# Ranking the experts of two mixture layers by their rows and letting the smaller ones share a 128-row block by twos

**Trace summary.** How to read it: one execution, slowest core, us unless ns; L and a number is a source line. 1 busy time by engine, 2 the same in 40 slices (tenths; PEclk the granted TensorE clock), 3 DMA queues, 4 the chain that set the end, 5 groups by cost and what they waited for, 6 DMA issues and landing times. The chain is left out here.

```text
span 4968.8 us, 36691 instructions
## 1 busy us (share of the span) xinstructions
PE 3860.4 (78%) x14514; PEld 2286.2 (46%) x14514; DVE 1623.3 (33%) x3039; ACT 844.1 (17%) x1772; POOL 99.7 (2%) x108
## 2 busy tenths in 40 slices
PE   4886866766668569889559999964999956999994
PEld 2643444434554336565334444434677633444442
DVE  2241244444553214333232222224233323222222
ACT  2211111111120234352100100002223200010001
POOL 0000000000000000000010000000000001000000
PEclk9998977777779779989679999985999968999997
DMA  4112133223221200001327778742211134777773
GB/s 131 38 68 66 47 89 89 69 72 89 77 78 68 73 7 11 18 1 43 150 92 313 296 310 313 312 182 72 51 26 26 39 133 167 298 308 313 312 310 145
DMA packets 274950, 658.62 MB, mean 133 GB/s; under 512 B 36718, under 2 KB 188590, under 8 KB 258318
## 3 DMA queue, kind: packets, MB, share of 16 engines
q1 hardware_dynamic: 262030, 612.02, 34.0%
q0 software_dynamic: 12736, 44.06, 2.4%
HBM read 608.85 MB, written 46.81 MB: 132 GB/s over the span
## 5 line engine op out<-in xcount | busy, mean ns | idle before, releaser
L185 PE MATMUL PS<-W,OT 128*128 128x512 f32 x2048 | 897.6, 596 | 46.3 <-DVE OT L1808 44.7
L185 PEld LDWEIGHTS PS<-W,OT 128*128 128x128 f32 x2048 | 385.3, 191 | 518.3 <-issue 461.3
L185 PE MATMUL PS<-W,e_aT 128*128 128x512 f32 x1024 | 456.6, 599 | 43.3 <-ACT e_aT L1790 43.3
L185 PE MATMUL PS<-hT,wq 128*128 128x512 f32 x576 | 294.5, 670 | 48.0 <-DMA rot<-in_c_dil_rot 23.9
L185 PEld LDWEIGHTS PS<-W,e_aT 128*128 128x128 f32 x1024 | 189.3, 190 | 272.9 <-issue 214.3
L319 PE MATMUL PS<-ident,hrow 128*128 128x128 f32 x256 | 58.9, 413 | 275.9 <-DVE hrow L300 212.9
L185 PE MATMUL PS<-wo,hT 128*128 128x512 f32 x576 | 253.7, 603 | 11.2 <-DMA wo<-in_na_w_out 7.4
L999 PE MATMUL PS<-ones,hrow 128*128 128x1 f32 x384 | 68.4, 299 | 237.2 <-ACT mod_cols L1019 217.5
L185 PEld LDWEIGHTS PS<-hT,wq 128*128 128x128 f32 x576 | 120.9, 216 | 220.0 <-issue 167.9
L224 DVE RECIPROCAL OT<-OT 128x512 f32<-128x512 f32 x64 | 214.6, 3353 | 2.2
L224 DVE TENSOR_SCALAR OT<-OT 128x512 f32<-128x512 f32 x64 | 27.3, 427 | 525.7 <-ACT OT L1784 525.7
(11 more groups left out here) (301 smaller groups left out, 4645.3 us busy)
## 6 DMA issues: line engine op xcount, KB each, us to landing
W<-in_moe_w_gate SPq DMA_DIRECT2D x64, 2048.0 KB, 14.3
W<-in_moe_w_up SPq DMA_DIRECT2D x64, 2048.0 KB, 19.6
W<-in_moe_w_down SPq DMA_DIRECT2D x64, 2048.0 KB, 9.2
y_dram<-OT SPq DMA_DIRECT2D x64, 512.0 KB, 14.9
wq<-in_w_in_b SPq DMA_DIRECT2D x54, 512.0 KB, 6.9
OT<-in_w_ada SPq DMA_DIRECT2D x24, 1024.0 KB, 5.1
hT<-in_w_ada SPq DMA_DIRECT2D x24, 1024.0 KB, 5.2
ws<-in_na_w_in SPq DMA_DIRECT2D x24, 512.0 KB, 5.7
```

The costliest lines, as they stand in the source:

```text
L185: last = T.matmul(out_ap, a, b, start=j == 0, stop=j == n - 1)
```

**Timings so far.**

| | before |
|---|---|
| time, median of 3 | 4973.05 us (4968.77 to 4976.04) |
| the profiled execution's own time | 4970.22 us |
| its span in the trace | 4968.8 us |
| TensorE busy | 3860.4 us, 78% |
| VectorE busy | 1623.3 us, 33% |
| ScalarE busy | 844.1 us, 17% |
| moved by DMA | 658.62 MB |
| loads of expert weights | 64 each of gate, up and down, 2048 KB each |

**Reference program.**

```python
def hier_moe(h, w_rg, b_rg, w_re, b_re, w_gate, w_up, w_down):    # 32 experts in 4 groups of 8
    pg = softmax(h @ w_rg + b_rg)                       # group
    g_sel = argmax(pg); p_gsel = pg[g_sel]
    le_sel = (h @ w_re + b_re).reshape(n, 4, 8)[:, g_sel]
    top_p, top_i = top_k(softmax(le_sel), 2)
    gate_w = p_gsel * top_p / sum(top_p)
    experts = g_sel * 8 + top_i                         # two experts for each token
    ...                                                 # rows sorted by expert, in blocks of 128
    def run_block(xb, e):                               # w_gate, w_up: [32, 1024, 512]; w_down: [32, 512, 1024]
        return (silu(xb @ w_gate[e]) * (xb @ w_up[e])) @ w_down[e]
    ...
    return sum over the two experts of y[row] * gate_w
```

**Change tried.** The experts are ranked on the chip by their number of rows. Experts 0 and 1 are given the first two ranks whatever their counts, so that their weights can be loaded before the ranking is known. The first 12 (layer 0) or 8 (layer 1) in rank have a block of 128 rows each. The others share blocks by twos, 64 rows for each: 10 and 12 shared blocks, so that a layer has 22 or 20 blocks and not 32. All one-expert blocks run first, then all shared ones. In a shared block a matmul takes 64 columns of the stationary operand, and the two experts' matmuls alternate; their outputs are the lower and the upper 64 partitions of the same PSUM bank. An expert with more rows than its 64 or 128 goes on in overflow blocks. The weights go through a ring of eight 2 MB slots, six of which exist before routing; loads name their expert by a register that is read from the ranked list. The block's indices are read from the table without a copy. The zeroing at the start is replaced by one transfer behind the load of `mem`. Routing is written with fewer and wider VectorE operations, and has 32x32 comparisons for the rank.

```diff
-MAXJ = ALLT // P - 1
-NBLK = NEXP + 2 * ALLT // P - 1
-NOV = NBLK - NEXP
+HALF = 64
+NFIX = 2
+
+NWIDE = (12, 8)
+NPAIR = tuple((NEXP - n) // 2 for n in NWIDE)
+NSET = tuple(a + b for a, b in zip(NWIDE, NPAIR))
+NOV = (13, 9)
+NBLK = max(a + b for a, b in zip(NSET, NOV))
...
+    tie = np.arange(31, -1, -1, dtype=np.float32)
+    tie[:NFIX] = 1.0e5 * np.arange(NFIX, 0, -1)
+    c["rank_tie"] = np.broadcast_to(tie, (P, 32)).copy()
+    c["zero_row"] = np.zeros((1, D), np.float32)
...
-    V.memset(hrow[0][:], 0.0).then_inc(*set_up.up("zero"))
-    sp.wait_ge(set_up.at("zero"))
-    for b in range(NEXP, NBLK):
-        Y.dma_start(y_dram[b * P:(b + 1) * P, :], hrow[0][:]).then_inc(*d_zero.up(b))
...
+        Y.dma_start(y_dram[min(NSET) * P:, :], A["c_zero_row"].to_broadcast([(NBLK - min(NSET)) * P, D])).then_inc(*d_zero.up())
...
+    def in_turn(layer):
+
+        wide, pairs = NWIDE[layer], NPAIR[layer]
+        rest = [(b, (b,)) for b in range(NFIX, wide)]
+        two = [(wide + b, (wide + 2 * b, wide + 2 * b + 1)) for b in range(pairs)]
+        out_ = [(b, (b,)) for b in range(NFIX)]
+        return out_ + rest + two
...
+        loads = []
+        for t in range(nb + 1):
+            if t < nb:
+                loads += [(t, w, s) for w in range(2) for s in range(len(blocks[t][1]))]
+            if t:
+                loads += [(t - 1, 2, s) for s in range(len(blocks[t - 1][1]))]
+        place = {l: q for q, l in enumerate(loads)}
...
+            slots = [sb(st, f"slot{n}", [P, KT * DEXP]) for n in range(NS - 2)]
...
+            def load_w(q, e):
+                if q >= NS:
+                    sp.wait_ge(w_used.at(layer, q - NS))
+                Y.dma_start(slot_of(q, loads[q][1]), weights_of(loads[q][1], e)).then_inc(*d_slot[q % NS].up(layer, q))
+
+            early = range(min(NS - 2, next(q for q, (t, w, s) in enumerate(loads) if t >= NFIX)))
+            for q in early:
+                load_w(q, blocks[loads[q][0]][1][0])
+            modulated_T(layer, 1, A["norm_ffn_2"][layer], tiles, to_dram=h_dram)
+            route(layer, n_t, idx, rows, wts, n_ov, ov_e, ranked)
+            slots.append(sb(st, "slot_a", [P, KT * DEXP]))
+            slots.append(hT[:].rearrange("p k c -> p (k c)")[:, 0:KT * DEXP])
+
+            def on_sp():
+                expert = {}
+                stored = 0
+                for q in range(len(early), len(loads)):
+                    t, w, s = loads[q]
+                    rank = blocks[t][1][s]
+                    if rank < NFIX:
+                        e = rank
+                    else:
+                        if rank not in expert:
+                            expert[rank] = nc.values_load(ranked[0:1, rank:rank + 1], engines=(mybir.EngineType.SP,),
+                                                          min_val=0, max_val=NEXP - 1)
+                        e = expert[rank]
+                    if w == 2 and s == 0 and t >= 2:
+                        store(t - 2)
+                        stored = t - 1
+                    load_w(q, e)
...
+            def product(t, w, bank, lhs, steps, cols, last):
+
+                sides = len(blocks[t][1])
+                m = P // sides
+                for k in range(steps):
+                    for s in range(sides):
+                        o = T.matmul(PS[s * m:(s + 1) * m, bank, :], lhs(k)[:, s * m:(s + 1) * m],
+                                     weight(t, w, s)[:, k, cols], start=k == 0, stop=k == steps - 1)
+                        if last and k == steps - 1:
+                            if s < sides - 1:
+                                o.then_inc(*w_used.up(layer, place[t, w, s]))
+                return o
...
+                    arrived(t, w)
+                    if t >= 2:
+                        pe.wait_ge((e_gate, a_ok)[w].at(layer, t - 2))
+                    o = product(t, w, 2 + 2 * n + w, lambda k: xT[:, k, :], KT, slice(0, DEXP), True)
+                    o.then_inc(*w_used.up(layer, place[t, w, len(blocks[t][1]) - 1]))
+                    gu_mm.mark(layer, t, w)
...
-                V.tensor_copy(ic[e % 2][:], idx[:, e:e + 1]).then_inc(*ic_ok.up(layer, e))
...
+            for e in (sp, pool):
+                e.wait_ge(d_zero.at())
+            count = nc.values_load(n_ov[0:1, 0:1], min_val=0, max_val=NOV[layer])
+            for i in range(NOV[layer]):
...
+                step(V.scalar_tensor_tensor, key[:], cnt[:], 32.0, tie[:], ALU.mult, ALU.add)
+                step(V.tensor_tensor, by[:], bc(key[:].unsqueeze(1), every), bc(key[:].unsqueeze(2), every), ALU.is_gt)
+                step(V.tensor_reduce, rank[:], by[:], AX, ALU.add)
+
+                step(V.tensor_scalar, base[:], rank[:], float(wide), float(HALF), ALU.min, ALU.mult)
+                step(V.scalar_tensor_tensor, base[:], rank[:], float(HALF), base[:], ALU.mult, ALU.add)
+                step(V.tensor_scalar, cap[:], rank[:], float(wide), float(HALF), ALU.is_lt, ALU.mult)
+                step(V.tensor_scalar, cap[:], cap[:], float(HALF), None, ALU.add)
+
+                step(V.tensor_tensor, over[:], cnt[:], cap[:], ALU.subtract)
+                step(V.tensor_scalar, novu[:], over[:], float(P - 1), 0.0, ALU.add, ALU.max)
+                step(V.tensor_scalar, novu[:], novu[:], 7, None, ALU.logical_shift_right)
...
```

More of the change, by code:

```diff
@@ L338, in build @@
     lat_tiles = [X[:, t, :] for t in range(CT, NT)]
[L339 removed]
+    d_gain, d_zero = landing("d_gain"), landing("d_zero")
     memx = ExitStack()
@@ L1666, in mixer_na @@
             gate_and_project("na", A["na_w_out_2"][0], None, list(range(CT, NT)), row_gates(st, 1, 0, False))
+    NS = 8
     d_route, d_idx, d_table = landing("d_route"), landing("d_idx"), landing("d_table")
     route_mm, route_act = signal("route_mm"), signal("route_act")
-    d_e = [[landing(f"d_e{w}{j}") for j in range(2)] for w in ("g", "u", "d")]
+    d_slot = [landing(f"d_slot{j}") for j in range(NS)]
     d_x, d_y, d_yg = ([landing(f"{n}{j}") for j in range(2)] for n in ("d_x", "d_y", "d_yg"))
@@ L1680, in moe @@
         dram = [A[f"moe_w_{n}_2"][layer] for n in ("gate", "up", "down")]
+        blocks = in_turn(layer)
+        nb = len(blocks)
+        loads = []
[5 more added lines that the diff above has]
+        place = {l: q for q, l in enumerate(loads)}
         with ExitStack() as st:
-            W = [[sb(st, f"W{w}{n}", ([P, KT, DEXP], [P, KT, DEXP], [P, DEXP // P, D])[w]) for n in range(2)] for w in range(3)]
-            ic = [sb(st, f"e_ic{j}", [P, 1], U32) for j in range(2)]
+            slots = [sb(st, f"slot{n}", [P, KT * DEXP]) for n in range(NS - 2)]
             aT = sb(st, "e_aT", [P, DEXP])
@@ L1705, in moe @@
[L1705 to L1723, removed]
-            def on_pool():
[L1726 to L1731, removed]
@@ L1733, in up_on_pe, with slot_of, weight @@
-            def up_on_pe(e):
-                n = e % 2
+            def slot_of(q, w):
+                return slots[q % NS][:].rearrange("p (t m) -> p t m", t=KT if w < 2 else DEXP // P)
+            def weight(t, w, s):
+                return slot_of(place[t, w, s], w)
+            def load_w(q, e):
+                if q >= NS:
+                    sp.wait_ge(w_used.at(layer, q - NS))
+                Y.dma_start(slot_of(q, loads[q][1]), weights_of(loads[q][1], e)).then_inc(*d_slot[q % NS].up(layer, q))
@@ new lines, in moe @@
+            early = range(min(NS - 2, next(q for q, (t, w, s) in enumerate(loads) if t >= NFIX)))
[13 more added lines that the diff above has]
+                        e = rank
+                    else:
+                        if rank not in expert:
[6 more added lines that the diff above has]
+                    load_w(q, e)
+                for t in range(stored, nb):
+                    store(t)
@@ new lines, in store @@
+            def store(t):
+                b = blocks[t][0]
+                sp.wait_ge(y_act.at(layer, t))
+                sp.wait_ge(y_dve.at(layer, t))
+                Y.dma_start(y_dram[b * P:(b + 1) * P, :], y[t % 2]).then_inc(*d_y[t % 2].up(layer, t))
+            def on_pool():
+                for t, (b, _) in enumerate(blocks):
+                    if t >= 2:
+                        pool.wait_ge(x_T.at(layer, t - 2, 1))
+                    G.indirect_dma_start(xe[t % 2], None, h_dram,
+                                         bass.IndirectOffsetOnAxis(ap=idx[:, b:b + 1], axis=0)).then_inc(*d_x[t % 2].up(layer, t))
@@ new lines, in arrived @@
+            def arrived(t, w):
+                for s in range(len(blocks[t][1])):
+                    q = place[t, w, s]
+                    pe.wait_ge(d_slot[q % NS].at(layer, q))
+            def product(t, w, bank, lhs, steps, cols, last):
[9 more added lines that the diff above has]
+                return o
@@ L1735, in up_on_pe @@
+            def up_on_pe(t):
+                n = t % 2
                 x3 = xe[n].rearrange("s (p t) -> s p t", t=KT)
-                pe.wait_ge(d_x[n].at(layer, e))
```

(188 more changed lines are left out.)

65 lines of the change are left out of this document (16 added, 49 removed).

**Outcome.** The edit saved 8.1% of the run time.

The changed kernel took 4569.13 us (4567.08 to 4573.98, four runs) against 4970.91 us: a ratio of 0.9195, 95% interval 0.9179 to 0.9211. It is 402 us faster, outside the stated range on the fast side.

The account below looks back on a forecast made before the run. TensorE was taken to bound the expert stages before the change, and DMA the shared pairs after it. The terms summed as 4973 - 278 - 30 + 60 - 21, about 4705 us, 8 in 10 between 4640 and 4900.

Parts of the forecast that it names:

- The two halves run side by side: In shared blocks, the two column halves were expected to overlap on TensorE, so a pair costs it about 24 us.
- halves one after the other: In shared blocks, 44.8 us a pair against 47.6; some 60 us in layers and 21 beside saved; about 4890, one in four.
- Shared blocks are bound by DMA: In the expert stages, a pair's transfers of 13.6 MB take 35 us, against about 24 us on TensorE.
- A DMA rate of 390 GB/s: In the expert stages, the estimated full DMA share, from 293 GB/s at 0.75 busy; it gave 35 us a pair.
- Imperfect overlap of the transfers, a lower clock between bursts and the tail take some 60 back: Against the expert-stage savings, these losses together were expected to cost some 60 us.
- Weights loaded ahead in the ring of eight slots save 30 us: In the expert stages, weights loaded ahead in eight slots were expected to give some 30 us more.
- 278: Expert stages of both layers: 636 against 762 us and 610 against 762 us, a saving of 278 us.
- The start saves 11 us: At the start, eleven zero writes take 10.9 us of issue ahead of loads ScalarE waits for; save 11 us.
- Routing saves 5 us a layer: In each layer's routing chain, 16 of 20 us DVE-busy, shortening was expected to save perhaps 5 us.
- The path to slower: Experts beyond the wide ones exceeding 64 rows run again in unoverlapped overflow blocks; nine plus serial halves give about 5430 us.

**Why the prediction was right in its mechanism and wrong in its size.**

**Main cause.** The kernel is 402 us faster because the matmuls of two experts, each with 64 columns, run side by side in the two column halves of TensorE, so that a pair of experts costs it 24 us and not 47.6. With both experts put into the same column half (the second one's rows added to the first one's, and all instructions, loads and waits kept) the kernel took 4890.3 us, 321 us more than the changed one, and a shared block 44.7 us. With all else of the change but no sharing it took 4953.5 us.

**The two halves run side by side: right, against a chance of one in four for the other way.** No trace of before could show it; the trace of after has two matmuls starting within 0.04 us. The gate product of two experts took 7.1 us after, and 13.9 us with both in one half, a factor of 1.96. For halves one after the other the forecast was 4890 us, and with both experts in one half the kernel took 4890.3. The period was right (44.7 us against 44.8); that the total fits to the microsecond is luck, since the expert stages gained 52 us and not 60 there, and the rest of the kernel 26 and not 21. The Trainium skill's page "TensorE: Matmul & The Clock Gate", section "Packing small matmuls — row/col tiling", gives 2.38 times for three column tiles; two tiles aren't in its table, and float32 isn't named.

**Shared blocks are bound by DMA: right.** With half of their weight loads left out the kernel took 4444.3 us and the period fell from 32 to 24.1 us.

**A DMA rate of 390 GB/s: mis-sized, and the largest miss of the sum, 64 us.** The forecast took 293 GB/s divided by a busy share of 0.75. Where the DMA engines were busy all the time they moved 420 GB/s, and a shared block, with its 13.6 MB, took 32.1 us and not 35. That is 22 x 2.9, about 64 us in all. In the rows of before the busy share was not proportional to the bytes, so dividing by it gave too little. The page "DMA: Bandwidth & Descriptors" of the Trainium skill, in "Specifications", gives 435 GB/s for the fabric and about 358 GB/s for one core's share of HBM; 420 GB/s of mostly HBM reads, on the one core that ran, fits the first and exceeds the second, and the measurement decides.

**"Imperfect overlap of the transfers, a lower clock between bursts and the tail take some 60 back": this step failed.** It was a guess with no row under it, and what the traces show is some 22 us. In the shared blocks nothing was lost that way: the DMA engines were busy throughout. The granted clock did fall to 0.92 there, but with loads left out it was 1.00 again, so TensorE ran slower only where it had waited for weights anyway. The loss lies at the ends of the two expert stages. From the first gather of tokens to the fourth, which marks the start of the second block, it took 7.6 us more than before in layer 0 and 7.4 in layer 1. From the last gather of tokens to the first gather of `y_dram`, with the longer periods of the three blocks in between taken off, it took 6 and 1 us more.

**Weights loaded ahead in the ring of eight slots save 30 us: mis-sized.** They saved 48 us, since three shared blocks in each layer took 24.1 us and not 32.1.

With these three terms the sum fits. The two expert stages went from 791.6 and 787.7 us to 625.6 and 586.5, 367 us less, and 278 + 64 + 48 - 22 makes 368. With them the forecast would have been 4705 - 64 - 38 - 18 = 4585 us. Of the other 16 us, 8 were gained outside the stages beyond the forecast (29 and not 21), and the rest is within the spread of the executions.

**The start saves 11 us: wrong.** The first work came 14.8 us earlier, but the new zeroing transfer of 7.9 MB took 41.5 us to land and held up a norm gain for 28 us; by the first expert load the kernel was 1.7 us later than before. That the gain waited for the transfer is read from the trace and wasn't tested by moving it.

**Routing saves 5 us a layer: right in kind, too small.** From the first store of normed rows to the first write of the routing table it went from 86.5 to 77.6 us in layer 0 and from 65.2 to 57.0 in layer 1. Another 5 us in each layer lie between the first weight load and that store (44.7 to 39.6 us and 40.6 to 35.4), where five weight loads and not six go out before the norm's gains; that link is argued from the timeline, not tested. The 4 us left of layer 1's 17.6 lie ahead of that, in the mixing and the mixer, and are not explained.

**The path to slower: did not occur.** No overflow block ran; the expert weights were loaded 64 times each, in either kernel.

**What to carry to other kernels.**

When a stationary operand fills only half the columns, give two independent products the two output halves and alternate them instruction by instruction; put one after the other, the same instructions lost 100 us of the gain here. Before such a step, work out what binds next, here DMA, from a stretch in which that resource is full, and don't scale a partly idle stretch by its busy share. Then mix blocks that are bound by the one with blocks that are bound by the other: with the same work in alternating order the kernel took 4477.4 us and not 4569.1. And look at what a large transfer runs beside: the zeroing, taken off the path at the start, fell on the next small load, and the weight loads released by the ranking went out beside the first gather of tokens, which then took 11.7 us to reach TensorE and not 4.9.

**What the runs showed of the hardware.**

With all matmuls of one column half placed before those of the other, a shared block took 34.7 us and not the 44.7 us of both experts in one half. A block has six changes of half with no transposes in between, so each hid about 1.66 us, or 3.9 matmuls of 0.43 us. The records have matmuls of one half starting before earlier ones in the program of the other half: one of the up product starts at 2939.01 us, and the last three of the gate product, which stand before it, at 2939.44, 2939.87 and 2940.30 us. The Trainium skill's page "TensorE: Matmul & The Clock Gate" says in "The mechanism" that matmuls start strictly in order; these records say otherwise for two column halves.

After some of the waits for weights TensorE fell to its lower level. In the changed kernel, after 3.89 us of waiting, matmuls of one half started 0.86 us apart for some 2.6 us, and then 0.43 us apart again:

```profile
3084.39 1.09 PE L1783 MATMUL PS<-slot_a,e_aT 128*64 128x512 f32 x1 [3.89 <-DMA hT<-in_moe_w_down]
...
3085.27 1.06 PE L1783 MATMUL PS<-slot_a,e_aT 128*64 128x512 f32 x1
...
3087.64 0.59 PE L1783 MATMUL PS<-slot_a,e_aT 128*64 128x512 f32 x1
...
3088.07 0.59 PE L1783 MATMUL PS<-slot_a,e_aT 128*64 128x512 f32 x1
```

It was not the same after every wait. After 3.84 us of waiting at 3041.75 us the matmuls still started 0.43 us apart at first and fell to 0.86 us only at 3043.06 us; after 1.64 us of waiting at 2966.01 us they kept the full level for the whole gate product (32 in 7.09 us).
